# Differential attention's scores from split keys and queries; one more unit in flight in sparse and forgetting attention

**Profiler page.** The page is one execution under the profiler, slowest core; times in us unless marked ns, Lnnn a source line. Parts: engine busy times, 40 slices in busy tenths (PEclk is TensorE's granted clock), DMA queues, the critical chain, the costliest instruction groups (busy, mean ns, idle before and its releaser), DMA issues.

```text
span 3154.7 us, 61167 instructions
## 1 busy us (share of the span) xinstructions
PE 2956.1 (94%) x21508; PEld 2806.7 (89%) x21508; DVE 2027.4 (64%) x4439; ACT 1538.0 (49%) x3325; POOL 563.1 (18%) x616
## 2 busy tenths in 40 slices
PE   8899789999999989988989999999988999999998
PEld 7698679999999977787889999999878789986998
DVE  6648977777776655459877666666573656555565
ACT  8442345555555533341445555555542455554554
POOL 4512670000010011014740000000140310022100
PEclk9899899999999987599999999999885989988899
DMA  4045216676676532045236555555541035531454
GB/s 153 14 142 175 84 59 218 209 231 223 211 231 200 180 114 87 26 150 167 69 107 213 186 182 184 182 184 185 156 134 54 1 121 181 179 118 43 134 181 139
DMA packets 140745, 458.05 MB, mean 145 GB/s; under 512 B 15792, under 2 KB 33584, under 8 KB 140592
## 3 DMA queue, kind: packets, MB, share of 16 engines
q1 hardware_dynamic: 135120, 436.75, 43.8%
q0 software_dynamic: 5472, 19.34, 2.1%
HBM read 446.52 MB, written 9.50 MB: 145 GB/s over the span
## 4 chain that ended last, share of the span: by engine, by line
PE 84%; DVE 9%; ACT 3%; POOL 2%; issue 1%; DMA 0%; POOLq 0%; DVEq 0%; ACTq 0%; SPq 0%
PE banks L769 64%; PE banks L927 3%; PE banks L904 3%; PE banks L1026 2%; PE banks L790 2%; POOL x_lo L2306 2%; PE banks L846 1%; PE banks L1112 1%; PE banks L1142 1%; PE banks L1169 1%; DVE arena L1868 1%; DVE arena L1881 1%; DVE arena L1834 1%; DVE arena L1827 1%; DVE arena L1828 1%
## 5 line engine op out<-in xcount | busy, mean ns | idle before, releaser
L501 DVE TENSOR_TENSOR w_lo<-ring,w_hi 128x512 fp32r<-128x512 f32 x1464 | 1020.7, 703 | 758.3 <-ACT w_hi L494 751.6
L494 ACT ACTIVATE w_hi<-ring 128x512 fp32r<-128x512 f32 x1464 | 916.7, 631 | 929.5 <-PE banks L769 884.2
L769 PE MATMUL banks<-x_hi,w_hi 128*128 128x256 f32 (+2 forms) x3136 | 909.8, 290 | 42.9 <-POOL x_lo L2306 21.0
L769 PE MATMUL banks<-x_lo,w_hi 128*128 128x256 f32 (+2 forms) x3136 | 903.5, 288 | 0.0
L769 PE MATMUL banks<-x_hi,w_lo 128*128 128x256 f32 (+2 forms) x3136 | 901.0, 287 | 0.0
L769 PE MATMUL banks<-gated_hi,w_hi 128*128 128x256 f32 x2560 | 728.7, 285 | 10.1 <-DVE gated_lo L1961 9.9
L769 PE MATMUL banks<-gated_hi,w_lo 128*128 128x256 f32 x2560 | 727.9, 284 | 0.0
L769 PE MATMUL banks<-gated_lo,w_hi 128*128 128x256 f32 x2560 | 726.6, 284 | 0.0
L769 PEld LDWEIGHTS banks<-x_hi,w_hi 128*128 128x128 f32 x3136 | 610.5, 195 | 53.1 <-issue 38.0
L769 PEld LDWEIGHTS banks<-x_hi,w_lo 128*128 128x128 f32 x3136 | 611.6, 195 | 0.0
L769 PEld LDWEIGHTS banks<-x_lo,w_hi 128*128 128x128 f32 x3136 | 610.6, 195 | 0.6
(11 more groups left out here) (311 smaller groups left out, 2946.8 us busy)
## 6 DMA issues: line engine op xcount, KB each, us to landing
ring<-in_peer_v SPq DMA_DIRECT2D x256, 512.0 KB, 3.5
ring<-in_peer_u SPq DMA_DIRECT2D x192, 512.0 KB, 3.6
arena<-in_peer_u SPq DMA_DIRECT2D x64, 512.0 KB, 3.6
ring<-in_mlp_up SPq DMA_DIRECT2D x64, 512.0 KB, 3.5
ring<-in_mlp_down SPq DMA_DIRECT2D x64, 512.0 KB, 3.5
ring<-w_peer_query SPq DMA_DIRECT2D x32, 512.0 KB, 3.6
ring<-w_fox_proj SPq DMA_DIRECT2D x24, 512.0 KB, 3.5
ring<-w_nsa_proj SPq DMA_DIRECT2D x20, 512.0 KB, 3.5
```

The source lines that it names most:

```text
L494: act.activation(w_hi[:, hn % SPLITS], raw_half(hn), ACT.Copy).then_inc(hi_ready, 1)
L501: dve.tensor_tensor(w_lo[:, hn % SPLITS], raw_half(hn), w_hi[:, hn % SPLITS].bitcast(F32), ALU.subtract)\
L769: mm = pe.matmul(out, w_at(w), x, start=start and j == 0, stop=stop and j == 2, skip_group_check=True)
```

**Timings so far.**

- median of 3 runs: 3154.8 us (3154.58 to 3156.24)
- profiled execution: 3156.59 us, span 3154.7 us
- mean granted TensorE clock: 0.933
- busy: TensorE products: 2956.1 us, 94%
- busy: TensorE weight loads: 2806.7 us, 89%
- busy: VectorE: 2027.4 us, 64%
- busy: ScalarE: 1538.0 us, 49%
- busy: GpSimd: 563.1 us, 18%
- chain that ended last: 84% TensorE, 9% VectorE, 3% ScalarE, 2% GpSimd

**Computes.**

```python
# differential attention: 8 heads, two 64-wide maps each, 256 queries, 272 keys
q = partial_rope((h @ wq).reshape(B, L, 8, 2, 64), pos) * 64 ** -0.5
k = partial_rope(k_flat.reshape(B, L, 8, 2, 64), pos)
s = einsum('bqhcd,bkhcd->bhcqk', q, k)
p = softmax(where(kpos <= qpos, s, -inf))
a = p[:, :, 0] - lam * p[:, :, 1]
o = rmsnorm(einsum('bhqk,bkhe->bqhe', a, v), subln_g) * (1 - lam_init)

# sparse attention: 16 heads, 64 wide
o = g0 * attend(q, k_compressed, v_compressed) + g1 * attend(q, k_sel, v_sel) + g2 * attend(q, k_win, v_win)

# forgetting attention: 16 heads, 64 wide, c = cumsum(log f)
p = softmax(where(causal, q @ k.T / 8 + c[t] - c[s], -1e30))
```

**Patch.** Differential attention gets its keys and queries as split float32r parts. The rotated chunk lands in a ring of three, ScalarE rounds it, GpSimd subtracts. The scores are three float32r products per map, always over all 272 keys, and the mask is one float32r product of the identity with a 256-wide window of a triangle that has zeros on both sides. For the first 128 queries, the window gives the keys behind the first 128 text tokens no mask; the exponential still reads only the first 144 keys of those units. In sparse and forgetting attention the turn of a unit comes three units behind its scores and the value product four behind, where two and three stood; the buffers of the maps go from three to four, and the compressed scores are issued behind those of the second unit.

```diff
-CONST_B = [("rope_mat", P), ("rope_cos", T0), ("rope_sin", T0), ("tri", P)]
+CONST_B = [("rope_mat", P), ("rope_cos", T0), ("rope_sin", T0), ("tri_wide", 3 * P)]
...
-        pair_p = cc(3, 2 * SEQ)
+        pair_p = cc(4, 2 * SEQ)
...
+        dk_hi, dk_lo = rounded("dk_hi", 2 * NC * SEQ, NC, T0), rounded("dk_lo", 2 * NC * SEQ + NC * T0, NC, T0)
+        tri_r = rounded("tri_r", tri_at, 3 * P)
...
+        def diff_rope_dst(g):
+            return rope_ring[:, g % 3, 0:T0 if g < NC else SEQ]
+        def diff_rope_parts(g):
+            return (dk_hi[:, g], dk_lo[:, g]) if g < NC else (q_hi[:, g - NC], q_lo[:, g - NC])
...
# TensorE, sparse and forgetting attention
-                if not fox:
-                    cmp_scores()
-                for u in range(len(units) + 3):
+                for u in range(len(units) + 4):
                     if u < len(units):
                         scores(u)
-                    if u == 2 and not fox:
+                    if u == 1 and not fox:
+                        cmp_scores()
+                    if u == 3 and not fox:
                         cmp_turn()
-                    if 2 <= u < len(units) + 2:
-                        turn(u - 2)
-                    if u >= 3:
-                        weigh(u - 3)
+                    if 3 <= u < len(units) + 3:
+                        turn(u - 3)
+                    if u >= 4:
+                        weigh(u - 4)
...
# TensorE, differential attention
                     for c in range(2):
-                        o, rows = banks[:, 2 * (u % 2) + c, 0:nk], slice(64 * c, 64 * c + 64)
-                        pe.matmul(o, qT[rows, hd, t * P:(t + 1) * P], kT[rows, hd, 0:nk], start=True, stop=False,
-                                  skip_group_check=True)
-                        mm = pe.matmul(o[:, nk - P:nk], ident, set_b["tri"], start=False, stop=True, skip_group_check=True)
+                        o, rows = banks[:, 2 * (u % 2) + c, 0:T0], slice(64 * c, 64 * c + 64)
+                        for n, (q, k) in enumerate(((q_hi, dk_hi), (q_lo, dk_hi), (q_hi, dk_lo))):
+                            pe.matmul(o, q[rows, hd, t * P:(t + 1) * P], k[rows, hd], start=n == 0, stop=False, skip_group_check=True)
+                        mm = pe.matmul(o[:, META:T0], ident_r[:, :], tri_r[:, (1 - t) * P:(3 - t) * P], start=False, stop=True,
+                                       skip_group_check=True)
...
-                pe.wait_ge(rope_done, s["r0"])
+                pe.wait_ge(tri_rounded, 1)
+                pe.wait_ge(rope_lo, 2 * NC)
...
# ScalarE, key and query projections
+            def diff_round(s, g0):
+                def one(m):
+                    if m >= 0:
+                        act.wait_ge(rope_done, s["r0"] + m + 1)
+                        act.activation(diff_rope_parts(g0 + m)[0], diff_rope_dst(g0 + m), ACT.Copy).then_inc(rope_hi, 1)
+                return one
             def kv_proj(s):
-                rope(s, s["n0"], 8, T0)
+                one = diff_round(s, 0)
+                rope(s, s["n0"], 8, T0, beside=lambda m: one(m - 2))
+                one(6)
+                one(7)
...
# ScalarE and VectorE, sparse and forgetting attention (the VectorE loop alike)
-                for u in range(len(units) + 4):
+                for u in range(len(units) + 5):
                     if u < len(units):
                         exps(u)
                     if u == 1 and not fox:
                         cmp_exps()
-                    if u == 3 and not fox:
+                    if u == 4 and not fox:
                         cmp_round()
-                    if 2 <= u < len(units) + 2:
-                        round_turned(u - 2)
-                    if u >= 4 and units[u - 4]["last"]:
-                        round_out(u - 4)
+                    if 3 <= u < len(units) + 3:
+                        round_turned(u - 3)
+                    if u >= 5 and units[u - 5]["last"]:
+                        round_out(u - 5)
...
# VectorE
-                if not fox:
-                    cmp_shift()
...
+                    if u == 1 and not fox:
+                        cmp_shift()
...
# GpSimd
+            def diff_rest(g):
+                hi, lo = diff_rope_parts(g)
+                pool.wait_ge(rope_hi, g + 1)
+                pool.tensor_tensor(lo, diff_rope_dst(g), hi.bitcast(F32), ALU.subtract).then_inc(rope_lo, 1)
```

More of the change, by code:

```diff
@@ L211, in build_program @@
         gain_both = sb("gain_both", [P, NC])
-        att_small = sb("att_small", [P, 4, 3, 2])
+        att_small = sb("att_small", [P, 4, 4, 2])
         arena_from = (nc.sbuf_base + 31) // 32 * 32
@@ L302, in build_program @@
         av = Carve()
-        qT = av(NC, SEQ)
-        kT = av(NC, T0)
+        av.at = 2 * NC * SEQ + 2 * NC * T0
         v_tok = av(3, D)
-        probs = av(3, 2, T0)
         probsT = av(2, 3 * P)
         square_out = av(P)
-        o_tok = av(NT, D)
-        av.at = max(av.at, 4 * NC * SEQ + 32 * P + 2 * SEQ + P)
+        tri_at = av.at
+        av.at = 4 * NC * SEQ + 32 * P + 2 * SEQ + P
+        assert tri_at + 3 * P <= av.at - P
         raw = av(2, T0)
@@ L321, in build_program @@
         ratios = av(2 * HEADS)
+        probs = av(3, 2, T0)
+        o_tok = av(NT, D)
+        rope_ring = av(3, T0)
+        assert av.at <= ARENA - (NC * T0 + 3 * T0)
         set_b = {}
@@ L445, in build_program @@
         sub_squared, sub_root_ready, sub_scaled = sem("sub_squared"), sem("sub_root_ready"), sem("sub_scaled")
+        tri_rounded = sem("tri_rounded")
         maps_mixed, o_kept = sem("maps_mixed"), sem("o_kept")
@@ L1121, in turn @@
                     for n, at in enumerate((SEQ + P, 0, SEQ)):
-                        mm = pe.transpose(banks[:, 2 + u % 2, n * P:(n + 1) * P], pair_p[:, u % 3, at:at + P], ident)
+                        mm = pe.transpose(banks[:, 2 + u % 2, n * P:(n + 1) * P], pair_p[:, u % 4, at:at + P], ident)
                     mm.then_inc(pair_turned, 1)
@@ L1603, in exps @@
                     act.wait_ge(pair_max, p0 + u + 1)
-                    if u >= 3:
-                        act.wait_ge(pair_turned, p0 + u - 2)
+                    if u >= 4:
+                        act.wait_ge(pair_turned, p0 + u - 3)
                     for t, n in enumerate((P, SEQ)):
-                        ins = act.activation(pair_p[:, u % 3, t * SEQ:t * SEQ + n], banks[:, u % 2, t * SEQ:t * SEQ + n], ACT.Exp,
-                                             bias=pair_neg_max[:, u % 3, t:t + 1], scale=SCALE,
-                                             accum_out=pair_row_sum[:, u % 3, t:t + 1])
+                        ins = act.activation(pair_p[:, u % 4, t * SEQ:t * SEQ + n], banks[:, u % 2, t * SEQ:t * SEQ + n], ACT.Exp,
+                                             bias=pair_neg_max[:, u % 4, t:t + 1], scale=SCALE,
+                                             accum_out=pair_row_sum[:, u % 4, t:t + 1])
                     ins.then_inc(pair_exp, 1)
@@ L1719, in _ @@
                 elif kind == "q_proj":
-                    rope(s, s["n0"], 8, SEQ)
+                    one = diff_round(s, NC)
+                    act.activation(tri_r[:, :], set_b["tri_wide"], ACT.Copy)
+                    act.activation(ident_r[:, :], ident, ACT.Copy).then_inc(tri_rounded, 1)
+                    rope(s, s["n0"], 8, SEQ, beside=lambda m, one=one: one(m - 2))
+                    one(6)
+                    one(7)
                     diff_lambda()
@@ L2039, in kv_proj @@
                 dve.wait_ge(consts_b_landed, 48)
-                rope(s, 8, T0, lambda m: kT[:, m], set_b["rope_sin"])
+                rope(s, 8, T0, diff_rope_dst, set_b["rope_sin"])
                 b = stages[s["at"] + 1]
@@ L2054, in q_proj @@
                 dve.reduce_sum(lam_sum, lam_tmp, AX_X).then_inc(lam_sums, 1)
-                rope(s, 8, SEQ, lambda m: qT[:, m], set_b["rope_sin"][:, META:T0])
+                rope(s, 8, SEQ, lambda m: diff_rope_dst(NC + m), set_b["rope_sin"][:, META:T0])
                 dve.wait_ge(lam_exps, 1)
@@ L2142, in maxima @@
                     dve.wait_ge(pair_scored, p0 + u + 1)
-                    steps.link(dve.reduce_max(pair_row_max[:, u % 3], banks[:, u % 2, :].rearrange("p (t k) -> p t k", t=2), AX_X))
-                    dve.tensor_scalar(pair_neg_max[:, u % 3], pair_row_max[:, u % 3], -SCALE, None, ALU.mult).then_inc(pair_max, 1)
+                    steps.link(dve.reduce_max(pair_row_max[:, u % 4], banks[:, u % 2, :].rearrange("p (t k) -> p t k", t=2), AX_X))
+                    dve.tensor_scalar(pair_neg_max[:, u % 4], pair_row_max[:, u % 4], -SCALE, None, ALU.mult).then_inc(pair_max, 1)
                 def scale_rows(u):
-                    cf = pair_coef_[:, u % 3]
+                    cf = pair_coef_[:, u % 4]
                     dve.wait_ge(pair_exp, p0 + u + 1)
                     if fox:
-                        dve.reciprocal(cf, pair_row_sum[:, u % 3]).then_inc(pair_coef, 1)
```

(47 more changed lines are left out.)

**Predicted.** TensorE was taken to set the pace in differential attention, at the lower clock. The sum was 3155 - 33 + 4 + 2 - 4 = 3124 us (about 3132 without the clock), range 3109 to 3138.

**Outcome.** The edit hardly moved the run time (-0.34%).

| | before | after |
|---|---|---|
| median of 9 runs each | 3156.1 us | 3144.55 us (3142.97 to 3148.21) |
| ratio, 95% interval | | 0.9966 (0.9956 to 0.9976) |
| profiled execution | 3156.59 us, span 3154.7 us | 3143.27 us, span 3141.3 us |
| mean granted TensorE clock | 0.933 | 0.936 |
| busy: TensorE products, weight loads | 2956.1, 2806.7 us | 2944.7, 2802.6 us |

The account below looks back on a forecast made before the run.

Parts of the forecast that it names:

- the price of the new scores: Differential attention: four rounded passes per map at about 0.23 us each, lower clock; 1.9 us per unit where 3.9 stood.
- The forecast's term for the stage: Differential attention gets shorter: -33 us in the sum; about 25 us at the lower clock, about 35 with the clock back.
- The other terms, +4, +2 and -4: Projections' added rounding and subtracting +4 us, longer pipeline drains in two stages +2, hidden wait of compressed scores -4.
- The clock: Differential attention: denser passes bring the upper clock back from mid short units, about 35 us in all; a little likelier.
- The comparison with sparse attention: With the clock back (0.98) as in sparse attention, other engines set the pace: 30 units in 86 us, 2.9 each.
- The added work in the projections: Rounding and subtracting the last key and query chunks, about 2 us behind each of two projections, +4 us.
- The deeper pipeline: Same VectorE and ScalarE order, drains about +1 us in each of two stages; moved compressed scores hide 3.7 us, -4.
- The strongest way to slower: Changed order leaves sparse attention at the lower clock throughout: 48 us over 32 units, about 3179 us; slower 0.03.

**Why the prediction was right in direction and wrong in size.**

**Main cause.** The measured 3144.55 us lies above the predicted range of 3109 to 3138 us, and the step that failed is the price of the new scores. The prediction took each of the four passes that replace two plain float32 products in a map's scores at the price of a pass in a projection, 0.23 us at the lower clock, 0.92 for a map. In the changed kernel a map takes 1.49 us. Three passes have 64 rows and the mask's has 128, and behind each change of the row count the weight load no longer runs a product ahead: it starts together with its own product, 0.22 to 0.25 us after the load before it ended, and three starts per map are 0.36, 0.51 and 0.40 us apart where 0.21 to 0.23 us stood without a change, 0.6 us more in all. With 128 rows in all four passes (both maps' scores added, so another output) a map took 0.89 us and the kernel 3109.04 us; with 128 rows in the scores and 64 in the mask it took 1.49 us again and the kernel 3144.99 us. The 0.6 us per map are 19 us over 32 maps, and with them the whole gain of the short units is gone: 0.78 + 0.72 = 1.50 us before, 1.49 after. Only the 272-key units gain, 6.07 to 5.19 us, eight times 0.88 us, the 7.0 us by which the stage is shorter. The forecast had 25 us for the stage at the lower clock.

The Trainium skill states such a stop in TensorEngine Tiling (Array Packing), Key Properties: changing the tiling mode, as opposed to only the tile, drains the TensorE. The trace agrees: the mode changes twice per map for 0.6 us at the lower clock, and with the mask on 64 rows, where only the tile changes between the maps, nothing stops between them. The same section of the Trainium skill says that different tiles can load and multiply in parallel, which the two maps did there, 1.20 us for both.

**The sum.** The forecast's term for the stage was -33 us and measured -7.0. Its working says about 35 us with the clock back and 25 without, and where the 33 comes from is not said. The other terms, +4, +2 and -4, were forecast at +2 together; the profiled executions have +1.3 ahead of the stage, -3.8 in the two later attentions and -3.9 in stages that the change does not touch, which no term had. So the miss would have been larger without time gained elsewhere. The forecast also took 1312 us for the end of the stage and from it 3.9 us for a 144-key unit. The stage ends at 1324.4 us and such a unit took 4.57 us (1251.07 to 1255.64); the gain was worked out from the maps alone, where the 3.1 us per unit are right (3.0), so this did not enter the sum.

**The clock.** The prediction held it a little likelier that denser passes bring the upper clock back in the middle of the short units, worth another 10 us. That step failed too: TensorE stayed at 1.2 GHz from 1233.4 to 1318.7 us. The pause ahead of the stage is not why: with that pause filled by 32 products the granted clock was 0.98 from 1237.4 to 1241.2 us, when the first scores ran, and 0.50 behind them, and the kernel took 3141.06 us. The row changes are the condition that two of the runs isolate: the kernel with 128 rows in all four passes ran at 2.4 GHz from 1240.0 to 1274.1 us and took 48.0 us for the stage, and the one with the same 128-row scores and the mask on 64 rows stayed at 1.2 GHz (0.50 over 1236 to 1304 us) and took 86.4 us. Of those 38 us about 19 are the stops at the lower clock (an estimate, 32 times 0.6 us), which leaves about 19 for the clock. Row changes within the maps are not the whole story: with 64 rows in all four passes (half of the queries without a mask, 3120.08 us, the stage 59.3 us) there was no stop within or between maps, and the clock still stayed down from 1236.9 to 1294.9 us. What of that kernel's work keeps it down stays open. It may be the plain float32 turns and value products, which fill more of a unit once the scores take only 1.20 us, or the changes that remain between the 64-row scores and the 128-row turns and around the 16-row value product. Each of the three kernels with other row counts had one run.

**The comparison with sparse attention** was where the step on the clock went wrong. There the scores of a unit are one 128-row product and then six 64-row ones of the same rows, so the row count changes once each way for seven passes, and from 2442 us on the stage runs at the upper clock (0.98). The forecast took over the price of a pass and the clock from there and from a projection, and did not look at the start distances in this stage's mix. The trace of before already showed such a stop: TensorE's weight load for a 64-row score product, at 1289.28 us behind the 128-row mask product, starts together with that product and carries 0.22 us of idle time with the mark "issue".

**The added work in the projections**, forecast at 4 us, cost 1.3 us: the value projection began where it had begun (1163.4 and 1163.3 us), and the first scores start 1.3 us later, at 1234.1 us, behind a GpSimd subtraction. Profiled executions whose code up to there is the same differ by about as much (their first scores start between 1233.8 and 1236.3 us), so the size of this term is uncertain.

**The deeper pipeline** (turn and value product one unit later in sparse and forgetting attention, the compressed scores moved) was forecast at +2 us for its drains and -4 for the compressed scores. The wait of the compressed turn fell from 3.7 to 1.5 us, sparse attention by 2.3 us and forgetting attention by 1.5 us. That it does not change the order between VectorE and ScalarE was not tested by itself. Alone, with differential attention as before, the deeper pipeline made the kernel 6.3 us faster (ratio 0.9980, 0.9971 to 0.9989), more than the 3.6 us that its two stages show. Between the two stages another 3.1 us went, and there two stretches at the lower clock are 3.4 us shorter each. With differential attention changed and the old order in the other two, the kernel took 3154.17 us, no measurable gain (ratio 0.9993, 0.9984 to 1.0003): the 7.0 us by which it was ahead at sparse attention shrank in the profiled execution by 4.6 us in forgetting attention, whose lower clock lasted 34 us instead of 24. So the measured 11.5 us are not the sum of two fixed parts. Shown is that the split scores make their stage 7.0 us shorter with either order behind, and that forgetting attention took 59.0 us with the deeper pipeline in six of six profiles and 60.5 and 65.1 us without. Why the same code of that stage spends 34 us at the lower clock in one kernel and 24 us in another is not shown.

**The strongest way to slower**, sparse attention at the lower clock throughout, did not come: its clock was 1.00 from 2442 to 2519 us in the changed kernel.

**What to carry to other kernels.**

Price a pass by the distance between starts in a mix like the new one, not by a run of equal products: a product with 128 rows among 64-row ones cost 0.6 us on top of its own time at 1.2 GHz (1.49 against 0.89 us for a map) and about 0.4 us at 2.4 GHz (0.88 against 0.50 us), more than a 272-column pass itself. Keep products of one row count together; here that would mean both masks first and then the 64-row scores of the two maps in turn, which the kernel with 64 rows in all four passes suggests (1.20 us for both maps) but which was not tried. A gain in one stage can be lost in another whose code is unchanged, because the time that it spends at the lower clock can differ (24 and 34 us for the same code of forgetting attention); so time each part alone as well as in the sum.

**What the runs showed of the hardware that was not expected.**

- A change of the number of rows stops TensorE in both directions. At the lower clock the distances were 0.36 us from a 64-row product of 272 columns to a 128-row one and 0.51 us from a 128-row one of 256 columns to a 64-row one, against 0.21 to 0.23 us without a change. The first product after that 0.51 takes another 0.40 to the next.
- Products on the lower and the upper 64 rows run side by side even when four of one half are issued ahead of the four of the other: starts 0.01 to 0.02 us apart, 1.20 us for eight passes.
- The same code of one stage, forgetting attention in the old order, took 60.5 us with 24 us at the lower clock and 65.1 us with 34 us.
- A TensorE whose rows say "busy" for 38.00 of 38.00 us can be at 1.2 GHz all that time, and one that is busy for 32.31 of 34.00 us at 2.4 GHz.
